# Encoder trunk on eight cores: the order of the three partial products in the slots with features on partitions

**Profiler page.** The page is one execution under the profiler, slowest core; times in us unless marked ns, Lnnn a source line. Parts: engine busy times, 40 slices in busy tenths (PEclk is TensorE's granted clock), DMA queues, the critical chain, the costliest instruction groups (busy, mean ns, idle before and its releaser), DMA issues.

```text
span 823.0 us, 9637 instructions; the slowest of 8 cores (818.5 to 823.0 us)
## 1 busy us (share of the span) xinstructions
PE 802.3 (97%) x3854; PEld 671.0 (82%) x3854; DVE 479.2 (58%) x634; ACT 382.4 (46%) x508; POOL 117.2 (14%) x130
## 2 busy tenths in 40 slices
PE   9899999999999999999999999999999999899996
PEld 7688878888788888888888888887886899778885
DVE  4774358889554233334333323345669875889896
ACT  4533358876334222231112222233355576877775
POOL 2202054345220111110000111021110010000000
PEclk9999999999999999999999999999999999999999
DMA  7523220103932222222331222222233136999990
GB/s 230 173 96 128 82 97 1 52 1 99 335 129 103 103 99 75 87 73 102 108 145 55 102 103 103 76 77 103 96 127 110 52 123 230 308 344 345 349 319 26
DMA packets 17900, 110.48 MB, mean 134 GB/s; under 512 B 2112, under 2 KB 2624, under 8 KB 5696
## 3 DMA queue, kind: packets, MB, share of 16 engines
q1 hardware_dynamic: 17856, 109.87, 38.4%
HBM read 109.34 MB, written 0.52 MB: 133 GB/s over the span
## 4 chain that ended last, share of the span: by engine, by line
PE 88%; DVE 5%; ACT 3%; issue 2%; DMA 1%; SPq 1%; ACTq 0%; DVEq 0%
PE bank L355 86%; DMA xT<-in_x 1%; ACT w_hi L776 1%; DVE w_lo L1200 1%; DVE w_lo L1240 1%; PE bank L538 0%; SPq L322 0%; ACT decay L887 0%; ACT sq L1055 0%; PE bank L498 0%; PE bank L737 0%; DVE ht L1213 0%; DVE o_gate L1370 0%; DVE hs L1358 0%; DVE den L1350 0%
## 5 line engine op out<-in xcount | busy, mean ns | idle before, releaser
L1200 DVE TENSOR_TENSOR w_lo<-raw,w_hi 128x2048 fp32r<-128x2048 f32 (+1 forms) x98 | 222.0, 2268 | 144.3 <-ACT w_hi L776 143.3
L776 ACT CAST w_hi<-raw 128x2048 fp32r<-128x2048 f32 (+1 forms) x99 | 185.2, 1874 | 94.5 <-PE bank L355 94.5
L355 PE MATMUL bank<-hB_hi,w_hi 128*128 128x512 f32 x392 | 153.6, 392 | 0.0
L355 PE MATMUL bank<-hB_lo,w_hi 128*128 128x512 f32 x392 | 152.5, 389 | 0.0
L355 PE MATMUL bank<-hB_hi,w_lo 128*128 128x512 f32 x384 | 149.4, 389 | 0.0
L976 ACT ACTIVATE silu<-silu 128x512 f32<-128x512 f32 x22 | 13.9, 633 | 166.0 <-DVE silu L1455 166.0
L355 PEld LDWEIGHTS bank<-hB_lo,w_hi 128*128 128x128 f32 x392 | 73.6, 188 | 15.4 <-issue 0.2
L355 PEld LDWEIGHTS bank<-hB_hi,w_hi 128*128 128x128 f32 x392 | 73.6, 188 | 15.4 <-issue 0.2
L355 PEld LDWEIGHTS bank<-hB_hi,w_lo 128*128 128x128 f32 x384 | 72.1, 188 | 14.9
L355 PE MATMUL bank<-hA_hi,w_hi 128*128 128x512 f32 x200 | 79.0, 395 | 3.7 <-POOL hA_lo L1747 1.2
L355 PE MATMUL bank<-hA_hi,w_lo 128*128 128x512 f32 x200 | 77.9, 390 | 0.0
(11 more groups left out here) (237 smaller groups left out, 1315.4 us busy)
## 6 DMA issues: line engine op xcount, KB each, us to landing
raw<-in_w SPq DMA_DIRECT2D x95, 1024.0 KB, 5.7
xT<-in_x SPq DMA_DIRECT2D x7, 512.0 KB, 8.5
raw<-in_w SPq DMA_DIRECT2D x6, 256.0 KB, 11.8
raw<-in_w_gate SPq DMA_DIRECT2D x2, 512.0 KB, 7.9
raw<-in_w SPq DMA_DIRECT2D x2, 512.0 KB, 3.5
raw<-in_w SPq DMA_DIRECT2D x4, 128.0 KB, 5.5
xT<-in_x SPq DMA_DIRECT2D x2, 256.0 KB, 4.5
w_a<-in_a SPq DMA_DIRECT2D x1, 512.0 KB, 3.8
```

The costliest lines, as they stand in the source:

```text
L355: return nc.tensor.matmul(out, lhsT, rhs, start=start, stop=stop)
L776: S.copy(w_hi[at][:, 0:w], raw[i][:, 0:w]).then_inc(w_hi_ready, 1)
L1200: V.tensor_tensor(w_lo[at][:, 0:w], raw[i][:, 0:w], w_hi[at][:, 0:w].bitcast(F32), ALU.subtract).then_inc(w_lo_ready, 1)
```

**Old kernel.**

| what | value |
|---|---|
| time, median of 3 | 838.43 us (836.46 to 922.56) |
| profiled execution: its own time | 824.87 us |
| its span on the slowest core | 823.0 us |
| spans of the 8 cores | 818.5 to 823.0 us |
| mean granted TensorE clock, by core | 0.995 to 0.999 |
| TensorE (PE) busy | 802.3 us, 97% |
| VectorE (DVE) / ScalarE (ACT) busy | 479.2 us, 58% / 382.4 us, 46% |
| GpSimd (POOL) busy | 117.2 us, 14% |
| HBM traffic | 109.34 MB read, 133 GB/s over the span |

**Computes.**

```python
def _trunk(x, ...):
    for i in range(DEPTH):                       # DEPTH = 2
        h = _rmsnorm(x, norm_mix_g[i])
        x = x + (_mlstm_mixer(h, ...) if i % 2 == 0 else _gla_mixer(h, ...))
        h = _rmsnorm(x, norm_ffn_g[i])
        x = x + _swiglu(h, ffn_w_gu[i], ffn_w_down[i])
    return _rmsnorm(x, norm_final_g)

def _swiglu(h, w_gu, w_down):
    g, u = jnp.split(h @ w_gu, 2, axis=-1)
    return (jax.nn.silu(g) * u) @ w_down
...
proj = h @ w_in          # in both mixers: q, k, v, gates
...
return y.astype(h.dtype) @ w_out
```

**Patch.** In `by_feature`, each contraction step k issued the three partial products of the first bank and then those of the second. Now it goes over the partial products outside and over the banks inside: high weights by high tokens, low weights by high tokens, high weights by low tokens, each for the first and then the second bank. The accumulation of a bank thus alternates with that of the other, the high part of the tokens (`h[0]`) moves in the first four matmuls of a step, and the low part (`h[1]`) in the last two. Number and shape of the instructions stay.

```diff
@@ -372,10 +372,10 @@
                 for k in range(KC):
                     if h_from is not None:
                         pe.wait_ge(ready, h_from + k + 1)
-                    for r, b in enumerate(outs):
-                        cs = slice(r * P, (r + 1) * P)
-                        last = three(bank[b][:, :], (hi[:, k, cs], lo[:, k, cs]), (h[0][:, k, :], h[1][:, k, :]),
-                                     k == 0, k == KC - 1)
+                    for i, (w, part) in enumerate(((hi, h[0]), (lo, h[0]), (hi, h[1]))):
+                        for r, b in enumerate(outs):
+                            last = mm(bank[b][:, :], w[:, k, r * P:(r + 1) * P], part[:, k, :],
+                                      k == 0 and i == 0, k == KC - 1 and i == 2)
                     if k in between:
                         for todo in between[k]:
                             todo()
```

**Outcome.** Run time went up by 1.3%.

| | before | changed |
|---|---|---|
| median of 12 executions each; the old kernel's three of the table before are among its 12 | 837.31 us | 838.22 us |
| lowest, highest | 823.71, 922.56 us | 836.57, 925.19 us |
| ratio as compared | | 1.013, interval 1.0077 to 1.0184 |
| timed again: median (29 and 12 executions) | 825.61 us | 825.51 us |
| ratio then | | 0.9999, interval 0.9986 to 1.0012 |

The first comparison says 1.3% slower, while the medians in its own table differ by 0.1%. It goes by the executions within about 1.5% of a kernel's own fastest: for the old order these are above all its two at 823.7 and 824.2 us, and for the changed one those near 837 us, since it was never met lower. Most executions of both lie on the same upper level: nine of the old order took 836.1 to 838.4 us, and nine of the changed one 836.6 to 838.8 us.

What follows compares the result with a forecast made beforehand. The prediction took TensorE to bound the kernel, busy for 97% of the span. Its one sum, 1656 reordered matmuls x 0 ns, meant no change: 837.8 us, range 832 to 843, with 0.91 for within 2%.

Steps and rivals of the forecast that it cites:

- the new order costs nothing per matmul: Reordered gate/up, down and gate slots: bank changes and repeated moving tiles leave the step at 0.22 to 0.23 us.
- 1656 matmuls times 0 ns: All reordered matmuls, 34 slots of 48 and the gate slot of 24, near 376 us of TensorE: no change.
- the loads of the stationary tiles stay hidden though none is repeated any more: Reordered slots: every matmul already has its own 188 ns load, which fits into the step with 39 ns over.
- no other engine gets its data earlier or later: Around the reordered slots: waits stay in place, both banks signalled only by the slot's last matmul.
- the term for the granted clock: TensorE's clock: the prediction states no such term; its sum holds only 1656 x 0 ns.
- The slower way that was named, a step 10 ns longer: Reordered slots: loads no longer wholly hidden, 17 us more, about 855 us; slower by over 2% had chance 0.04.

**Why the time stayed where it was, and why the prediction still failed.**

**The main cause of the measured 1.013 is a granted clock, not the order.** In the changed kernel's profiled execution, 836.57 us, six cores took 819.2 to 822.5 us, and cores 6 and 7 took 834.7 and 834.8 us, because from about 717 us on their TensorE was granted 0.81 of its clock. The same 456 matmuls from 712 us to the end, almost all of them the last channel mixer's and none of them reordered, took 114.34 us of TensorE on core 7 and 101.38 us on core 0. The ratio 1.013 set the changed kernel's executions near 837 us mainly against the old kernel's two near 824 us. In the channel mixer of core 7, 10 steps took 2.62 us (starts 760.03 and 762.65 us), 262 ns each; core 0 did 15 in 3.40 us, 226.7 ns each:

```profile
760.03 0.43 PE L355 MATMUL bank<-w_lo,a_hi 128*128 128x512 f32 x1
760.29 0.43 PE L355 MATMUL bank<-w_hi,a_lo 128*128 128x512 f32 x1
...
762.65 0.43 PE L355 MATMUL bank<-w_hi,a_lo 128*128 128x512 f32 x1
```

```profile
759.23 0.39 PE L355 MATMUL bank<-w_hi,a_lo 128*128 128x512 f32 x1
...
762.63 0.39 PE L355 MATMUL bank<-w_hi,own_lo 128*128 128x512 f32 x1
```

After the drop come 394 matmuls of 512 columns (the last 4 of the output projection, 22 slots of 12, and 126 in the down slots), and 394 x 35.3 ns is 13.9 us. Measured are 14.3 us between core 7 and a core that has its full clock there (100.05 us, core 1 of the old kernel); core 0 lost 1.3 us of its own, at half clock around 723 us, which leaves the 13.0 us. The loads and splits of the stage were not what made the pair late. VectorE is busy for 92 to 93 us on both cores, and from 700 us on TensorE's longest entry of waits on core 7 is the one that the old kernel has on a core in time:

```profile
PE bank L355 <- DVE own_lo L1650: 3.0, 2, 1.6
```

**That the new order costs nothing per matmul: right, and measured.** The forecast took 1656 matmuls times 0 ns from two facts of the old trace: steps of 226.7 ns where the bank changes at every third matmul, steps of 226.8 ns where it stays the same for 33. With the bank changing at every matmul the step is 226.7 ns. With the kernels timed again side by side, the changed one had a ratio of 0.9999, interval 0.9986 to 1.0012, and its undisturbed cores (a clock of at least 0.993) spanned 820.95 us in the median against 821.0 us. Alternating the banks alone, with the tokens' high part moving only twice in a row, gave 1.0003.

**That the loads of the stationary tiles stay hidden though none is repeated any more: right.** In the reordered slots the loads take 188 ns before and after, inside a step of 226.7 ns. Each repeated tile was already loaded anew in the old kernel, so that nothing was lost with the repeats.

**That no other engine gets its data earlier or later: right.** Both banks are signalled by the slot's last matmul in either order, and VectorE and ScalarE are busy for 479.8 and 381.7 us against 479.2 and 382.4 us.

**The step that failed is the last one: from 1656 x 0 ns to "no change" of a single time near 837.8 us.** It put the term for the granted clock at nothing without a reason; the runs show two levels of one kernel, near 824 and near 837 us, 13 us or 1.6% apart, and the comparison came out at 1.013. The forecast treated the old kernel as having one time, and gave a difference of zero for the comparison. The numbers at hand spoke against one time: the three times before were 836.46, 838.43 and 922.56 us, but the profiled execution took 824.87 us, 1.6% below, with all eight cores at a clock of 0.995 or more. Its rows belonged to the lower level and the median to the upper one. The forecast carried its zero from one to the other without asking which level a comparison would meet. The measured 838.22 us lay in its range of 832 to 843 us, but only because the first executions met mostly the upper level, which is luck; timed again, the same kernel took 825.51 us, below the range. What it needed was a range that reached from 824 to 843 us, and a rival in which a pair of cores at a lower clock moves the time, or a comparison of few executions, by 1.6% either way with no change of the kernel.

**The slower way that was named, a step 10 ns longer, did not happen.** Whether an order of matmuls can make the clock drop more frequent isn't excluded by these counts for small effects: near 824 us were nine of 12 executions of the changed kernel, nine of 12 and 20 of 29 of the old one when timed again, and none of 12 against two of 12 at first. Nothing in them asks for it. The same old kernel was mostly on the upper level at first and mostly on the lower one later; why is not known. What decides that one pair of cores and not another gets the lower clock in an execution was not found, and making the last channel mixer lighter did not settle it: an execution 13 us up did not appear in 12 executions, but the kernel of before, run beside them, showed that only twice in 10.

**What to carry to other kernels.**

- Where the profiled execution and the timed median differ by more than the repeats of either, settle first which level each is on: the list of cores with span and clock shows it in one look. Compare the cores at full clock with each other; here that turned an apparent 1.3% into 0.0%.
- This stream of 512-column matmuls with its weight loads hidden did not care which of two banks it accumulated in, nor whether the moving tile was the last one's (226.7 ns each time): reorder such a stream for the sake of waits and buffers, not for the step. Check first that the old trace already holds each pattern, as it did here.
- A group's busy time on the page can fall merely because its members now stand side by side and overlap; read the distance between starts.

**What the runs showed of the hardware.**

The clock drop. In the changed kernel's profiled execution TensorE ran densely on all eight cores for 700 us at a mean granted clock of 1.00, busy for 689 to 692 us of them. At about 717 us, in the middle of a run of matmuls, cores 6 and 7 were granted 0.81, a value between the levels of 1.2 and 2.4 GHz, and kept it to the end, while cores 4 and 5 of the same die had means of 0.995 and 0.997. Core 7 was then moving 336 GB/s; core 5 moved 360 GB/s and kept 1.00, so that traffic alone does not decide. Where the cores are on record, each execution 12 to 20 us above the lower level had such neighbours, (0, 1), (2, 3), (4, 5) or (6, 7), one pair or more of them. The executions over 900 us are wider: all four cores of one die are low, and in one of the old kernel, 933.14 us, all four had a mean of 0.813 to 0.816 over the whole span. The Trainium skill, "TensorE: Matmul & The Clock Gate", section "Seeing it yourself", tells of a peak-current limiter that grants 13/16 of the clock to a whole die soon after a third core of it starts dense matmuls. The value agrees with the 0.81 of this trace. The extent agrees in that execution of 933.14 us, and not in the traced one, where a pair fell and not the die. The time does not agree with the trace, since eight cores ran densely for 700 us without it, nor with the 45 of 65 executions on one chip in which every core had a mean of 0.993 or more. The measurement decides.

The short drop. Core 0 of the same execution stood for 1.38 us up to 721.35 us and was then granted 0.50, the level of 1.2 GHz: seven steps from 721.80 us took 2.99 us, 427 ns each. Such short drops are part of the spread among cores that are not late. In the old kernel's profiled execution core 2, with 823.0 us, has one around 724 us (0.50 from 724 to 726 us) and one between 620 and 640 us (0.91 over it), and core 3, with 818.5 us, has neither.

The price is smaller than the clock. A step of 226.7 ns became 262 ns, 1.16 times and not the 1.23 times of 1 / 0.81. At both lower clocks the step is what 512 columns take at one column per cycle: 263 ns at 0.81 of 2.4 GHz, 427 ns at 1.2 GHz. At the full clock it is 226.7 ns where 512 columns at 2.4 GHz would take 213.3 ns. So some 13 ns of each step at the full clock do not show at the lower ones. That something outside the array holds them, and is hidden when the array slows down, is a reading and not tested; the order of the banks and the repeats of the moving tile are excluded as the cause.
